# Expert tiles of a mixture of experts: down product of tile i-1 set behind the gate and up products of tile i

## The diff under test

TensorE takes the gate and up products of tile i, the whole turn of the rows of tile i+1, and then the down product of tile i-1. The first tiles, the last ones and the further tiles are written out beside the loop. ScalarE, VectorE and SyncE follow that order: in one turn of its loop ScalarE takes out the turned `hid` of tile i-1, splits its down chunks, takes Silu of tile i, the turned rows of tile i+1, the gate and up chunks of tile i+1, and then the whole result row of tile i-1 in one copy, of which VectorE took one half. Counts of used and split chunks are kept apart for gate and up (4) and down (2). On GpSimd only the name of the awaited count changes. The number of buffers is the same.

```diff
@@ -400,18 +401,30 @@
                     for b in range(2):
                         sp.wait_ge(hn2_out[b], 16 * T // 2)
                 sp.dma_start(by_row(ew_raw, c), expert_chunk(0, c)).then_inc(ew_in[c], 16)
-            with sp.Fori(0, NE - 1) as i:
-                for c in range(CHUNKS):
-                    sp.wait_ge(chunk_used, CHUNKS * i + c + 1)
-                    sp.dma_start(by_row(ew_raw, c), expert_chunk(i + 1, c)).then_inc(ew_in[c], 16)
+            def load_gate_up(n, weights):
+                for c in range(GU):
+                    sp.wait_ge(gu_used, GU * (n - 1) + c + 1)
+                    sp.dma_start(by_row(ew_raw, c), expert_chunk(weights, c)).then_inc(ew_in[c], 16)
+            def load_down(n, weights):
+                for c in range(DN):
+                    sp.wait_ge(dn_used, DN * (n - 1) + c + 1)
+                    sp.dma_start(by_row(ew_raw, GU + c), expert_chunk(weights, GU + c)).then_inc(ew_in[GU + c], 16)
+            load_gate_up(1, 1)
+            with sp.Fori(1, NE - 1) as i:
+                load_gate_up(i + 1, i + 1)
+                load_down(i, i)
+            load_down(NE - 1, NE - 1)
             sp.wait_ge(eid_ready, 2)
...
@@ -568,8 +581,7 @@
                 pool.tensor_copy(idx2[:, :], slots[:, bass.ds(n - 1, 1), 1]).then_inc(idx2_set, 1)
                 fetch_rows(n + 1, idx1_set, n)
                 pool.wait_ge(slots_ready, 1)
-                pool.wait_ge(ya_done, n)
-                pool.wait_ge(yb_done, n)
+                pool.wait_ge(y_done, n)
                 pool.wait_ge(idx2_set, n)
                 pool.indirect_dma_start(
                     out=y_dram, out_offset=bass.IndirectOffsetOnAxis(ap=idx2[:, 0:1], axis=0),
...
-            def if_another(split, o):
-                with act.If(expert_of(act, o) < NE):
-                    split()
-            def tile(i, ahead):
-                act.wait_ge(chunk_used, CHUNKS * i + 2)
+            def gate_out(i):
+                act.wait_ge(gu_used, GU * i + 2)
                 nc.scalar.activation(gact[:, :], bank(0), ACT.Silu).then_inc(silu_done, 1)
-                split_chunks(i, range(AHEAD, CHUNKS))
+            def hid_out(i):
                 act.wait_ge(hid_turned, i + 1)
                 copy(actT_hi[:, :, :], bank(4).rearrange("p (k n) -> p k n", n=P)).then_inc(actT_hi_done, 1)
-                turn_rows(i + 1)
-                ahead(lambda: split_chunks(i + 1, range(AHEAD - 1)))
-                act.wait_ge(chunk_used, CHUNKS * i + CHUNKS)
+            def y_from_psum(i):
+                act.wait_ge(dn_used, DN * i + DN)
                 act.wait_ge(idx2_set, i + 1)
-                copy(y[:, 0:BANK], bank(6)).then_inc(ya_done, 1)
-                ahead(lambda: split_chunks(i + 1, range(AHEAD - 1, AHEAD)))
+                copy(y[:, :], PS[3][:, :]).then_inc(y_done, 1)
+            def split_another(o):
+                with act.If(expert_of(act, o) < NE):
+                    split_gate_up(o + NE)
             act.wait_ge(mixed, 2 * T)
-            split_chunks(0, range(AHEAD))
+            split_gate_up(0)
+            split_down(0, (0,))
             act.wait_ge(gd_ready, 1)
             nc.scalar.activation(gexp[:, :, :], gd[:, :, :], ACT.Exp).then_inc(gexp_done, 1)
             act.wait_ge(dm_ready, 1)
             nc.scalar.activation(r8["e2"][:, :], r8["dm"][:, :], ACT.Exp).then_inc(e2_done, 1)
             turn_rows(0)
-            with act.Fori(0, NE - 1) as i:
-                tile(i, lambda split: split())
...
+            turn_rows(2)
+            split_gate_up(2)
+            y_from_psum(0)
+            with act.Fori(2, NE - 1) as i:
+                hid_out(i - 1)
+                split_down(i - 1)
+                gate_out(i)
+                turn_rows(i + 1)
+                split_gate_up(i + 1)
+                y_from_psum(i - 1)
+            hid_out(NE - 2)
+            split_down(NE - 2)
+            gate_out(NE - 1)
+            turn_rows(NE)
+            y_from_psum(NE - 2)
+            hid_out(NE - 1)
+            split_down(NE - 1)
+            y_from_psum(NE - 1)
             act.wait_ge(eid_ready, 2)
-            tile(NE - 1, lambda split: if_another(split, 0))
-            more_tiles(act, lambda o, _: tile(o + NE, lambda split: if_another(split, o + 1)))
+            split_another(0)
+            def more(o, _):
+                gate_out(o + NE)
+                turn_rows(o + NE + 1)
+                split_down(o + NE)
+                hid_out(o + NE)
+                y_from_psum(o + NE)
+                split_another(o + 1)
...
-            def tile(i, ahead):
-                split_chunks(i, range(AHEAD, CHUNKS))
-                dve.wait_ge(chunk_used, CHUNKS * i + 4)
+            def product_out(i):
+                dve.wait_ge(gu_used, GU * i + GU)
                 dve.wait_ge(silu_done, i + 1)
                 dve.tensor_tensor(hid[:, :], bank(1), gact[:, :], ALU.mult).then_inc(hid_done, 1)
+            def hid_out(i):
                 dve.wait_ge(actT_hi_done, i + 1)
                 dve.tensor_tensor(actT_lo[:, :, :], bank(4).rearrange("p (k n) -> p k n", n=P),
                                   actT_hi[:, :, :].bitcast(F32), ALU.subtract).then_inc(actT_lo_done, 1)
...
+            split_gate_up(2)
+            with dve.Fori(2, NE - 1) as i:
+                hid_out(i - 1)
+                split_down(i - 1)
+                product_out(i)
                 turn_rows(i + 1)
-                ahead(lambda: split_chunks(i + 1, range(AHEAD - 1)))
-                dve.wait_ge(chunk_used, CHUNKS * i + CHUNKS)
-                dve.wait_ge(idx2_set, i + 1)
-                dve.tensor_copy(y[:, BANK:], bank(7)).then_inc(yb_done, 1)
-                ahead(lambda: split_chunks(i + 1, range(AHEAD - 1, AHEAD)))
-            turn_rows(0)
...
@@ -1345,50 +1423,78 @@
                 if part:
                     ins.then_inc(rows_turned, 1)
-            def tile(i):
-                pe.wait_ge(xT_lo_done, i + 1)
-                for side in range(2):
-                    for kk in range(KD):
-                        c, row = 2 * side + kk // (KD // 2), kk % (KD // 2)
-                        if row == 0:
-                            pe.wait_ge(ew_lo_done, CHUNKS * i + c + 1)
-                        ins = product(bank(side), xT_hi[:, kk, :], xT_lo[:, kk, :], by_row(ew_hi, c)[:, row, :],
-                                      by_row(ew_lo, c)[:, row, :], kk == 0, kk == KD - 1)
...
+            def down(i):
                 pe.wait_ge(actT_hi_done, i + 1)
                 for kk in range(F // P):
-                    c, row = 4 + kk // 2, kk % 2
-                    if row == 0:
-                        pe.wait_ge(ew_lo_done, CHUNKS * i + c + 1)
+                    if kk % 2 == 0:
+                        pe.wait_ge(dn_lo_done, DN * i + kk // 2 + 1)
                     for b in range(2):
                         cols = slice(BANK * b, BANK * b + BANK)
                         for w in (ew_hi, ew_lo):
...
+            def gate_and_up(i):
+                pe.wait_ge(xT_lo_done, i + 1)
+                side(i, 0)
+                side(i, 1)
+                turn_rows(i + 1, 0)
+                turn_rows(i + 1, 1)
+            def overlapped(i):
+                turn_hid(i - 1)
+                gate_and_up(i)
             pe.wait_ge(lg_done, T)
             pe.wait_ge(slots_ready, 1)
             turn_rows(0, 0)
             turn_rows(0, 1)
-            with pe.Fori(0, NE) as i:
-                tile(i)
+            gate_and_up(0)
+            overlapped(1)
+            down(0)
+            with pe.Fori(2, NE) as i:
+                overlapped(i)
+                pe.wait_ge(y_done, i - 1)
+                down(i - 1)
+            turn_hid(NE - 1)
+            pe.wait_ge(y_done, NE - 1)
+            down(NE - 1)
             pe.wait_ge(eid_ready, 2)
...
-            more_tiles(pe, lambda o, _: tile(o + NE))
+            def more(o, _):
+                gate_and_up(o + NE)
+                turn_hid(o + NE)
+                pe.wait_ge(y_done, o + NE)
+                down(o + NE)
```

More of the change, by code:

```diff
@@ L71 @@
 CHUNKS = 6
-AHEAD = 5
+GU, DN = 4, 2
 CHUNK = 3 * D * F // CHUNKS // P
@@ L303, in build @@
         ew_in = [sem(f"ew_in{c}") for c in range(CHUNKS)]
-        ew_hi_done, ew_lo_done = sem("ew_hi_done"), sem("ew_lo_done")
+        gu_hi_done, gu_lo_done, dn_hi_done, dn_lo_done = (
+            sem(n) for n in ("gu_hi_done", "gu_lo_done", "dn_hi_done", "dn_lo_done"))
         rows_in, rows_turned, xT_hi_done, xT_lo_done = sem("rows_in"), sem("rows_turned"), sem("xT_hi_done"), sem("xT_lo_done")
[L306 to L309, removed]
+        gu_used, dn_used, silu_done, hid_done, hid_turned, actT_hi_done, actT_lo_done = (
+            sem(n) for n in ("gu_used", "dn_used", "silu_done", "hid_done", "hid_turned", "actT_hi_done", "actT_lo_done"))
+        y_done, y_out, idx_first, idx1_set, idx2_set, moe_done = (
```

(153 more changed lines are left out.)

## The computation

```python
N_EXPERTS = 32; D_MODEL = 1024; D_FF_EXPERT = 512; TOP_K_IN_GROUP = 2
order = jnp.argsort(flat_id)               # token copies, sorted by expert
xs = xt[order // TOP_K_IN_GROUP]           # 2048 rows of 1024
hg = lax.ragged_dot(xs, w_gate, sizes)     # 1024 -> 512
hu = lax.ragged_dot(xs, w_up, sizes)
ys = lax.ragged_dot(jax.nn.silu(hg) * hu, w_down, sizes)   # 512 -> 1024
ys = ys * gates.reshape(-1)[order][:, None]
out = jnp.zeros((T, D)).at[tok].add(ys)
```

## The kernel as it stood

| | us |
|---|---|
| median of 3 runs (1342.76 to 1346.14) | 1343.95 |
| the profiled execution's span | 1342.0 |
| TensorE busy, of the span | 1164.7 |
| VectorE / ScalarE / GpSimd busy | 853.9 / 686.6 / 409.3 |
| from 880 to 1000: TensorE / VectorE / ScalarE busy, of 120 | 110.25 / 100.11 / 90.73 |
| from 880 to 1000: granted clock, DMA busy share, GB/s | 1.00, 0.95, 355 |
| from 1120 to 1240: the same three | 0.99, 0.90, 328 |
| from 640 to 1290: GpSimd idle until the result copy (32 times) | 237.6 |
| from 640 to 1290: GpSimd idle until the scatter has landed (27 times) | 187.8 |
| from 640 to 1290: TensorE idle until `hid` (32 times) | 47.1 |

### Its profile

How to read it: one execution, slowest core, us unless ns; L and a number is a source line. 1 busy time by engine, 2 the same in 40 slices (tenths; PEclk the granted TensorE clock), 3 DMA queues, 4 the chain that set the end, 5 groups by cost and what they waited for, 6 DMA issues and landing times.

```text
span 1342.0 us, 15278 instructions
## 1 busy us (share of the span) xinstructions
PE 1164.7 (87%) x5248; PEld 912.2 (68%) x5249; DVE 853.9 (64%) x819; ACT 686.6 (51%) x829; POOL 409.3 (30%) x454
## 2 busy tenths in 40 slices
PE   5999999999999899913999898998998998999970
PEld 4888888645656688812777776777777777777750
DVE  5322166655567332274778786887887887887856
ACT  5222211343466312130767776687787777777640
POOL 4056089622157300160112221232232321312210
PEclk9999999955799699955999998999999999999995
DMA  8111110300000310140898998999999988989839
GB/s 284 59 48 47 50 29 1 126 0 0 1 1 1 126 47 32 66 169 26 316 330 313 355 333 298 333 362 347 365 348 347 357 326 314 355 296 325 322 137 375
DMA packets 117257, 267.33 MB, mean 199 GB/s; under 512 B 15073, under 2 KB 15713, under 8 KB 117217
## 3 DMA queue, kind: packets, MB, share of 16 engines
q1 hardware_dynamic: 106272, 245.82, 50.3%
q0 software_dynamic: 9792, 16.80, 3.5%
q10 hardware_dynamic: 1152, 4.19, 0.8%
HBM read 259.96 MB, written 25.69 MB: 213 GB/s over the span
## 4 chain that ended last, share of the span: by engine, by line
PE 76%; DVE 9%; issue 5%; DMA 4%; POOL 3%; ACT 3%; POOLq 0%; DVEq 0%; SPq 0%; ACTq 0%
PE ps L1373 10%; PE ps L1246 10%; PE ps L1248 10%; PE ps L1247 10%; PE ps L1221 7%; PE ps L1147 6%; PE ps L1378 4%; PE ps L1157 4%; PE ps L1159 4%; PE ps L1158 4%; PE ps L1241 3%; DMA ew_raw<-in_expert_w_down 2%; DVE hid L1114 2%; ACT actT_hi L596 1%; POOL rp L492 1%
## 5 line engine op out<-in xcount | busy, mean ns | idle before, releaser
L1097 DVE TENSOR_TENSOR ew_lo<-ew_raw,ew_hi 128x2048 fp32r<-128x2048 f32 x193 | 433.6, 2288 | 79.6 <-ACT ew_hi L596 79.6
L596 ACT ACTIVATE ew_hi<-ew_raw 128x2048 fp32r<-128x2048 f32 x198 | 369.2, 1916 | 61.7 <-DMA ew_raw<-in_expert_w_down 58.4
L1246 PE MATMUL ps<-ew_hi,xT_hi 128*128 128x512 f32 x528 | 206.7, 392 | 2.5 <-DVE xT_lo L1102 2.5
L1248 PE MATMUL ps<-ew_hi,xT_lo 128*128 128x512 f32 x528 | 206.5, 391 | 0.0
L1247 PE MATMUL ps<-ew_lo,xT_hi 128*128 128x512 f32 x528 | 206.4, 391 | 0.0
L574 POOL DMA_INDIRECT expert_rows<-y,idx x33 | 64.2, 1944 | 243.0 <-DVE y L1122 243.0
L1157 PE MATMUL ps<-w_hi,hn_lo 128*128 128x512 f32 x320 | 125.7, 393 | 1.2 <-DVE w_lo L815 1.2
L1159 PE MATMUL ps<-w_hi,hn_hi 128*128 128x512 f32 x320 | 125.1, 391 | 0.0
L1158 PE MATMUL ps<-w_lo,hn_hi 128*128 128x512 f32 x320 | 125.1, 391 | 0.0
L1373 PE MATMUL ps<-ew_hi,actT_hi 128*128 128x512 f32 x264 | 112.8, 427 | 10.0 <-ACT actT_hi L596 10.0
L1246 PEld LDWEIGHTS ps<-ew_hi,xT_hi 128*128 128x128 f32 x528 | 99.7, 189 | 23.6 <-issue 2.9
(11 more groups left out here) (235 smaller groups left out, 1966.3 us busy)
## 6 DMA issues: line engine op xcount, KB each, us to landing
ew_raw<-in_expert_w_gate SPq DMA_DIRECT2D x66, 1024.0 KB, 8.1
ew_raw<-in_expert_w_up SPq DMA_DIRECT2D x66, 1024.0 KB, 9.1
ew_raw<-in_expert_w_down SPq DMA_DIRECT2D x66, 1024.0 KB, 6.4
w_raw<-in_w_in SPq DMA_DIRECT2D x40, 256.0 KB, 2.7
yin<-expert_rows SPq DMA_DIRECT2D x8, 1024.0 KB, 12.0
xin<-in_x SPq DMA_DIRECT2D x8, 512.0 KB, 8.1
wo_raw<-in_w_out SPq DMA_DIRECT2D x1, 4096.0 KB, 12.8
h<-in_x SPq DMA_DIRECT2D x8, 512.0 KB, 6.7
```

The lines of the kernel that those rows point to most:

```text
L596: return nc.scalar.activation(dst, src, ACT.Copy)
L1097: dve.tensor_tensor(ew_lo[:, c, :], ew_raw[:, c, :], ew_hi[:, c, :].bitcast(F32), ALU.subtract)\
L1246: pe.matmul(dst, hi, w_hi, start=first, stop=False)
L1248: return pe.matmul(dst, lo, w_hi, start=False, stop=last)
```

## A guess before measuring

The prediction took a one-tile circle through GpSimd's scatter and gather as the bound: 30 x (27 - 20.35) = 200 us, plus some 5 us for the extra tile, gave 1548 us, range 1490 to 1635.

## Timing with the edit

The kernel now needs 21.6% more time.

| | us |
|---|---|
| before, median of 4 runs (1342.03 to 1346.14) | 1343.36 |
| after, median of 4 runs (1623.98 to 1638.42) | 1631.62 |
| ratio, 95% interval | 1.2165 (1.2106 to 1.2224) |
| the profiled executions' spans, before and after | 1342.0, 1636.3 |

The kernel became 21.7% slower. The head of the page of the kernel after: busy time of each engine, and from its second part the 40 slices of 41 us for TensorE, its granted clock (the part of its full clock, 2.4 GHz, that TensorE was given, in tenths) and the DMA engines. Behind it, the rows of TensorE and the DMA engines of the kernel before, in slices of 33.6 us.

What follows compares the result with a forecast made beforehand.

Steps and rivals of the forecast that it cites:

- such a circle: Turned rows, splits, result copy, scatter, gather and next turn wait on each other through one tile, slowing the kernel; slower: 0.93.
- The period: Expert stage: time per tile forecast at 27 us against 20.35 before, over 30 turns, adding 200 us.
- the landing of the gather: GpSimd's fetch of rows until they arrive: put at 5 us, between 2.1 and 8.3, with weight loads mostly done.
- the forecast's own sum: All links of the one-tile circle with the gather landing at its old median of 8.3 us: 30.1 us.
- the turn of the rows: TensorE's turn of the gathered rows and the step to ScalarE: 2 x 0.60 us plus 0.09.
- The other links: xT_hi and four splits 8.44 us, whole result row 1.02, to the scatter 0.87, scatter to gather 10.19.
- scatter to gather: On GpSimd, from the scatter of a result to the next fetch of rows: 10.19 us.
- The end: The one extra tile after the loop, now without overlap, was to add some 5 us.
- The removed stops: TensorE's stop before each down product (gate x up, its turn, copy to actT) goes: at most about 1.5 us a tile.
- The forecast's other side: Scatter and gather land fast enough for a circle under 19 us; removed stops win, near 1304 us; faster: 0.05.
- The clock: A lower TensorE clock in the idler periods was named as an upper risk, with no size given.

## Afterwards

### Why the prediction was right in its mechanism, and where its sizes were off

**The main cause.** On GpSimd the gather of the rows of tile i+2 stands behind the landed scatter of result i-1. The change puts the copy of that result behind the turn and the four splits of tile i+1, in the same period. Turn, splits, copy, scatter, gather and the next turn then form a circle with one tile in it. Its length, 29.06 us from the split of one tile's rows at 1015.85 us to the next at 1044.91, is the time per tile (the period). TensorE's products run beside it: the down product ended at 1021.7, ahead of the copy at 1023.99, and the gate and up products at 1033.3, ahead of the turn at 1042.91. With GpSimd's pairing alone moved by one tile, and everything else as changed, the kernel took 1309.98 us in place of 1631.62, and the mean period fell from 29.40 to 18.43 us. That is the whole loss and more.

**Direction and path: right.** The forecast was slower, by such a circle, 1548 us (1490 to 1635). The measured 1631.62 lies at the upper edge of the range. TensorE did idle for the gathered rows, 273.2 us in 30 waits, against 0.3 us before. With the result copied before the fourth of the four splits the kernel took 1599.36 us and the period fell by 1.07 us of the split's 1.8: the splits are in the circle, as forecast.

**Where the 84 us between forecast and result came from.** Two terms were too small, by 62 and 29.5 us. The sizes below are of the profiled execution, whose span grew by 294.3 us where the median grew by 288.3; 3 us came back in the first two intervals.

- The period was put at 27 us, 6.65 over the old one, for 30 tiles: 200 us. It was 29.40 us for 29 tiles: 262 us. The wrong link is above all the landing of the gather, put at 5 us because the weight loads "will be mostly done when the gather goes out". It took 6.64 us in the period read, 6.6 at the median. The loads were not done. With the 8.3 us of the kernel before left in, the forecast's own sum was 30.1 us, nearer than 27. Windows of the kernel after over the parts of one period (the down product, the gate and up products, TensorE's idle time, the turn of the rows). The columns are start and end, length, busy us of TensorE, its weight loads, VectorE, ScalarE and GpSimd, then granted clock, DMA busy share, GB/s:

```profile
1015.40:1021.70 6.30, 6.30 (x26) 5.15 (x26) 4.22 (x3) 5.86 (x4) 0.00 (x0) 0.87 0.00 0
1021.70:1033.30 11.60, 11.59 (x53) 9.26 (x51) 11.01 (x6) 8.10 (x7) 2.72 (x1) 1.00 0.96 319
1033.30:1042.80 9.50, 0.00 (x0) 0.00 (x0) 0.69 (x1) 0.00 (x0) 1.34 (x3) 0.72 0.93 351
1042.80:1044.50 1.70, 1.59 (x8) 1.59 (x9) 0.00 (x0) 0.00 (x0) 0.00 (x0) 0.50 0.00 0
```

The DMA engines are idle while the down product runs, and 93% busy just while TensorE waits for the scatter and the gather. The loads of the next gate and up chunks are released by the gate and up products, which end at 1033 us; the gather at 1036.27 falls among them. A period with free DMA time on average (share 0.63 to 0.67 in windows of 120 us from 640 to 1480) had little where it was needed. The last period of the loop, which releases no further gate and up loads, supports this. Its scatter, and that of the period ahead of it, with the gathers behind them and the windows between:

```profile
1496.24 2.71 POOL L586 DMA_INDIRECT expert_rows<-y,idx  x1 [17.23 <-issue]
...
1506.71 1.04 POOL L573 DMA_INDIRECT xg<-hn_rows,idx  x1 [0.78 <-POOL idx L569]
1525.06 2.72 POOL L586 DMA_INDIRECT expert_rows<-y,idx  x1 [17.31 <-issue]
...
1531.78 2.85 POOL L573 DMA_INDIRECT xg<-hn_rows,idx  x1 [0.78 <-POOL idx L569]
```

```profile
1496.20:1506.70 10.50, 7.79 (x35) 6.12 (x33) 7.75 (x5) 4.33 (x3) 3.01 (x3) 1.00 1.03 354
1525.06:1531.78 6.72, 6.72 (x32) 5.55 (x31) 5.09 (x4) 4.22 (x3) 3.08 (x4) 1.00 0.56 224
```

Scatter to gather took 10.47 us at a DMA share of 1.03 and 6.72 at 0.56, with the same 2.7 us on GpSimd itself. That is one pair of periods; no run changed the loads alone. The second link is the turn of the rows, 2.00 us to the next xT_hi in place of 1.29: the granted clock is 0.50 there, that is 1.2 GHz, after 9.6 us without work. The other links, estimated at 20.52 us together, measured 20.42 in this period. In the mean of 28 periods scatter to gather was 10.86 us, against 10.19 in the forecast and 10.51 in the period read, which is most of what the mean period of 29.40 has over 29.06.

- The end was put at 5 us, without working, and cost 34.5. Before, the splits of the extra tile's weights overlapped the tile ahead of it; now ScalarE takes them only after the last result. The rows of ScalarE, and of TensorE at the turn of the extra tile's rows, at the last expert's down product and at the extra tile's first product, show it:

```profile
1562.86 1.02 ACT L608 ACTIVATE y<-ps 128x1024 f32<-128x1024 f32 x1 [7.69 <-PE ps L1456]
1563.78 7.30 ACT L608 ACTIVATE ew_hi<-ew_raw 128x2048 fp32r<-128x2048 f32 x4
```

```profile
1536.92 1.97 PE L1225 MATMUL ps<-ident,xg 128*128 128x128 f32 x8 [3.17 <-DMA xg<-hn_rows,idx]
...
1554.80 0.77 PE L1451 MATMUL ps<-ew_hi,actT_hi 128*128 128x512 f32 x1 [8.16 <-DVE ew_lo L1153]
...
1568.15 0.77 PE L1324 MATMUL ps<-ew_hi,xT_hi 128*128 128x512 f32 x1 [5.33 <-DVE ew_lo L1146]
```

TensorE stands 3.17, 8.16 and 5.33 us there, 16.7 of the 27.7 us that the last interval grew. The longest stop is the other single buffer: the down products of the last two experts now follow each other with no gate and up product between them, and the second has to wait until its chunks are loaded into the buffers of the first and split. What the rest is made of was not taken apart. With GpSimd's pairing mended the end still costs 25 us: the last interval was 38.70 against a mean of 20.35 before, and from the last hid product to the end it took 54.45 against 47.7. So 25 of the 34.5 us belong to the new order; the other 9.4 went with the circle.

**The removed stops.** TensorE's stops before each down product were priced at 1.5 us a tile. With GpSimd's pairing mended, the period of 18.43 us is 1.92 under the old mean, 56 us over 29 tiles; with 2.8 us more won in the first two intervals and 25 lost at the end, 33 us are left. That the removed stops are all of the 1.92 us was not shown. The forecast's other side, about 1304 us if the circle fitted under 19 us, is close to the 1309.98 us measured once it was opened. That closeness is in part luck: each tile gained more than the forecast gave it, and the end cost 25 us in place of 5. And the circle did not come under 19 us by fast transfers; it was given two tiles.

**The other part of the change.** ScalarE's one copy in place of two halves, put alone into the kernel before, took 1340.29 us (1335.96 to 1348.37) against 1343.96 (1337.5 to 1354.95), no difference that can be told: it is not the cause of the loss.

**The clock.** The granted clock fell to 0.83 in the expert stage, and this is a consequence: it came back to 1.00 when the waits went. It costs 0.7 us a period in the turn, which is in the circle; the slower down product behind the turn ended at 1021.7, ahead of the copy at 1023.99, and is not.

**The price of such a transfer.** The Trainium skill, "DMA: Bandwidth & Descriptors", section "Anatomy of one DMA — SWDGE (gpsimd) path", puts a DMA from GpSimd at about 2.0 us and bytes / 436e3. The fetches and scatters of a tile are not full ones, as this row of the page of the kernel after shows:

```profile
q0 software_dynamic: 9792, 16.80, 2.7%
```

It is GpSimd's queue: 68 transfers, 16.80 MB, a mean of 0.25 MB. That is what 2048 rows of 4 KB are, fetched and scattered once; the slots without a row move nothing. By the page's figure such a transfer is an estimate of 2.6 us. Only the shortest landings here, 2.1 us of a gather and 2.6 of a scatter, are near; the medians were 6.6 us for the gather and 9.1 for the scatter. The Trainium skill, "Trainium Kernel Development and Optimization", section "Key Constraints", says that the DMAs of all queues run on the same 16 engines and interleave. The busy share of 0.93 in the stretch in which the gather ran beside the weight loads fits that.

### What to carry to other kernels

When a software pipeline gets one stage deeper, follow every buffer with a single copy around its whole circle, through the engines that the diff leaves alone: here GpSimd's pairing "fetch, then scatter the result before" was right for the old depth and had to be moved by one tile too. That no engine is full is a sign of a circle. Its links are read between two occurrences of the same instruction; they always add up to the distance, so the proof is an edit that opens the circle or shortens one link. Price a transfer in it by the DMA share of the moment at which it will run, not by the mean of the stage. Count the first and the last tiles of a new order by themselves, and look there for single buffers whose load no longer has other work to hide behind.

### What the runs showed of the hardware

- With one split of 1.8 us moved behind the result copy, the period fell by 1.07 us. The link itself gave 1.42 us, as the copy then met the end of the down product, and in the mean the gather landed 0.52 us later, with the same work.
- A scatter and the step to the next gather took 10.47 us at a DMA busy share of 1.03 and 6.72 us at 0.56.
- After 9.6 us without work TensorE had a granted clock of 0.50 (1.2 GHz) through the turn of the rows; the eight turns took 1.97 us there, and 1.03 us at 1581.62 us, where the clock was 1.00. The clock was 0.87 over the 6.3 us of down product behind it, and 1.00 in the product stage after that.
- With GpSimd's pairing mended, TensorE was busy 117 of 120 us and the DMA engines' share was 1.00 to 1.01 in the same windows, at 364 to 379 GB/s: the weight loads and the products are then both nearly full. From this one would expect that a still shorter period has to take work from both; no run tried it.
